# Encoder layer on eight cores: ring loads moved ahead of the decay loads, queries projected ahead of the output gate

## The edit

In the forward pass: TILE_PLAN has the queries' slot (qa) ahead of the output gate's (gr), and TensorE projects in that order. SyncE issues two slots of the next tile's ring ahead of the load of the saved queries (X1) that waits for the end of the down projection. ScalarE applies the gate's SiLU behind logarithm and exponentials. VectorE rotates two blocks of queries between centring and decayed keys, two between the decays. TensorE waits for the folded keys M0 and M1 at the matmuls that read them. In the backward pass the transposes of the rotated keys, and their copy on ScalarE, move behind the next tile's forget projection. At the start, identity and constants are loaded apart, and memsets move behind the first norms.

```diff
-TILE_SLOTS = ((("fzf", 4096), ("gr", 4096), ("qa", 4096)) + ...
+TILE_SLOTS = ((("fzf", 4096), ("qa", 4096), ("gr", 4096)) + ...
-TILE_PLAN = (["fzf", "gr", "qa"] + ...
+TILE_PLAN = (["fzf", "qa", "gr"] + ...
@@ TensorE
+    def k_tr(s):
+        ps = begin(DENSE, "kT", s)[:, :].bitcast(BF16)
+        for i in range(4):
+            pe.wait_ge(*M.at("krope", s, i))
+            ins = pe.transpose(ps[:, i * 128:(i + 1) * 128], M.qtok[:, s % 2, i * 128:(i + 1) * 128], M.identb[:])
+        ins.then_inc(M.full("kT", s), 1)
...
             rows(M.wring[:, 0, :], hd, nTk, T, DENSE, ("fz", s, hd))
         if s:
+            k_tr(s - 1)
             kt_tr(s - 1)
             chunk_in(s - 1, 0)
...
-        ps = begin(DENSE, "kT", s)[:, :].bitcast(BF16)
-        for i in range(4):
-            pe.wait_ge(*M.at("krope", s, i))
-            ins = pe.transpose(ps[:, i * 128:(i + 1) * 128], M.qtok[:, s % 2, i * 128:(i + 1) * 128], M.identb[:])
-        ins.then_inc(M.full("kT", s), 1)
...
+        n, wt = weights("qa")
+        for b in range(4):
+            toks(lambda k: nT[:, k, b * 128:(b + 1) * 128], wt, 512, ALL8, ("qa", t, b))
+        left(n, "qa", t, 3)
         n, wt = weights("gr")
         for hd in range(4):
             rows(wt, hd, nTk, T, ALL8, ("gr", t, hd))
         left(n, "gr", t, 3)
-        n, wt = weights("qa")
-        for b in range(4):
-            toks(lambda k: nT[:, k, b * 128:(b + 1) * 128], wt, 512, ALL8, ("qa", t, b))
-        left(n, "qa", t, 3)
...
         n1, wo1 = weights("wo1")
-        m0, M0 = weights("M0")
-        m1, M1 = weights("M1")
...
         tr(("n2", t, 1), ALL8)
+        m0, M0 = weights("M0")
+        m1, M1 = weights("M1")
+        mem_w = (M0, M1)
         mem_s(0)
@@ ScalarE
+    def k_evict(s):
+        act.wait_ge(*M.full_at("kT", s))
+        tok0 = (NT - 1 - s) * T
+        act.copy(M.KT[:, tok0:tok0 + T], M.ps("kT", s)[:, :].bitcast(BF16)[:, 0:512]).then_inc(M.evicted("kT", s), 1)
...
         if s:
+            k_evict(s - 1)
             s16(s - 1, 0)
...
-        for hd in range(4):
-            act.wait_ge(*M.full_at("gr", t, hd))
-            act.activation(X1[:, OG0 + hd, :], M.ps("gr", t, hd)[:, :], AF.Silu).then_inc(M.evicted("gr", t, hd), 1)
         if t == 0:
             act.wait_ge(*M.at("vo_st0"))
         for hd in range(4):
             log_f(q, hd)
         exps(q)
+        for hd in range(4):
+            act.wait_ge(*M.full_at("gr", t, hd))
+            act.activation(X1[:, OG0 + hd, :], M.ps("gr", t, hd)[:, :], AF.Silu).then_inc(M.evicted("gr", t, hd), 1)
@@ VectorE
-        for hd in range(4):
-            scan(q, hd)
-        centre(q)
-        for hd in range(4):
-            decayed(q, hd)
-        for b in range(4):
+        def q_rope(b):
             dve.wait_ge(*M.full_at("qa", t, b))
...
+        for hd in range(4):
+            scan(q, hd)
+        centre(q)
+        q_rope(0)
+        q_rope(1)
+        for hd in range(4):
+            decayed(q, hd)
+            if hd < 2:
+                q_rope(2 + hd)
         ktok_evict(q)
@@ SyncE, end of forward tile t
             sp.dma_start(out=M.PF[:, 0:4, :], in_=M.ob_d[t + 1]).then_inc(M.landing("ob_ld", t + 1), 16)
-            ring_to(b0 + np_)
+            ring_to(b0 + np_ + 2)
             sp.wait_ge(*M.at(f"sq_st{(NT - 2 - t) % 2}", NT - 2 - t))
             for b in range(4):
                 sp.wait_ge(*M.full_at("dn", t, 1, b))
             sp.dma_start(out=M.X1[:, 4:8, :], in_=M.sqs_d[t + 1]).then_inc(M.landing("sq_ld", t + 1), 16)
```

More of the change, by code:

```diff
@@ L29 @@
                ("wqt0", 4096), ("wqt1", 4096), ("wmo0", 4096), ("wmo1", 4096))
-TILE_SLOTS = ((("fzf", 4096), ("gr", 4096), ("qa", 4096)) + tuple((f"mg{j}", 3072) for j in range(8))
+TILE_SLOTS = ((("fzf", 4096), ("qa", 4096), ("gr", 4096)) + tuple((f"mg{j}", 3072) for j in range(8))
               + (("wo0", 4096), ("wo1", 4096)) + tuple((f"up{j}", 4096) for j in range(JF // 2))
@@ L35 @@
 MEM_SLOTS = ("M0", "M1", "VO0", "VO1")
-TILE_PLAN = (["fzf", "gr", "qa"] + [f"mg{j}" for j in range(8)] + ["wo0", "wo1"] + list(MEM_SLOTS)
+TILE_PLAN = (["fzf", "qa", "gr"] + [f"mg{j}" for j in range(8)] + ["wo0", "wo1"] + list(MEM_SLOTS)
              + [f"up{j}" for j in range(JF // 2)] + [f"dn{h}{c}" for h in range(2) for c in range(3)])
@@ L522, in pe_program @@
     normed("nm", 0, 2)
+    k_tr(q)
     kt_tr(q)
@@ L681, in mem_s @@
             pe.wait_ge(*M.evicted_at("tr", "n2", t, b))
-            for hp, wt in ((0, M0), (1, M1)):
+            for hp, wt in enumerate(mem_w):
                 toks(lambda k: nT[:, k, b * 128:(b + 1) * 128], wt, 512, ALL8, ("ms", t, b, hp))
@@ L831, in x_square @@
         square(("n1", s, b), M.H[:, b, :])
-    act.wait_ge(*M.at("const"))
+    def k_evict(s):
+        act.wait_ge(*M.full_at("kT", s))
+        tok0 = (NT - 1 - s) * T
+        act.copy(M.KT[:, tok0:tok0 + T], M.ps("kT", s)[:, :].bitcast(BF16)[:, 0:512]).then_inc(M.evicted("kT", s), 1)
     for b in range(4):
         x_square(0, b)
+    act.wait_ge(*M.at("const"))
     act.wait_ge(*M.at("lb_d"))
@@ L901, in act_program @@
         exps(s)
-        act.wait_ge(*M.full_at("kT", s))
-        tok0 = (NT - 1 - s) * T
-        act.copy(M.KT[:, tok0:tok0 + T], M.ps("kT", s)[:, :].bitcast(BF16)[:, 0:512]).then_inc(M.evicted("kT", s), 1)
     q = NT - 1
@@ L908, in act_program @@
     VmT = M.P[:, 4:8, :].rearrange("p a t -> p (a t)")
+    k_evict(q)
     s16(q, 0)
@@ L1183, in rope @@
         return ins, t1, PF[:, 5, 256:256 + 16 * nh].rearrange("p (h c) -> p h c", c=16), dv[:, :, 0:16]
+    dve.wait_ge(*M.at("ident_ld"))
+    dve.tensor_copy(M.identb[:], M.cs("ident")).then_inc(M.event("identb"), 1)
+    dve.wait_ge(*M.at("gain_ld0"))
+    for b in range(4):
+        scaled(("n1", 0, b), M.H[:, b, :], M.G[:, GMIX, :])
     dve.wait_ge(*M.at("con_ld"))
-    dve.tensor_copy(M.identb[:], M.cs("ident")).then_inc(M.event("identb"), 1)
     dve.tensor_copy(M.bandb[:, 0, :], M.cs("band_prev"))
     dve.tensor_copy(M.bandb[:, 1, :], M.cs("band_next"))
-    dve.wait_ge(*M.at("gain_ld0"))
     dve.wait_ge(*M.at("const"))
-    for b in range(4):
-        scaled(("n1", 0, b), M.H[:, b, :], M.G[:, GMIX, :])
     dve.wait_ge(*M.at("par_ld"))
@@ L1503, in pool_program @@
     pool.memset(M.sm[:, 48:49], EPS)
[L1504 to L1508, removed]
+    pool.memset(M.sm[:, 49:50], -0.5).then_inc(M.event("half"), 1)
+    pool.wait_ge(*M.at("half"))
     for i, (name, L) in enumerate(P1_SLOTS):
@@ L1513, in pool_program @@
         rstd(("n1", 0, b))
+    pool.memset(M.onesV[:], 1.0 / 128)
+    pool.memset(M.carry[:], 0.0)
+    pool.memset(M.U[:], 0.0)
+    pool.memset(M.V[:], 1.0).then_inc(M.event("const"), 1)
     casts = 0
@@ L1574, in x_rows @@
         return M.x_d[r0:r0 + 128, :]
+    ident = slice(CON_AT["ident"][0], CON_AT["ident"][0] + 128)
     sp.dma_start(out=M.H[:, 0, :], in_=x_rows(0, 0)).then_inc(M.landing("x_ld0", "x", 0), 16)
-    sp.dma_start(out=M.con[:], in_=M.con_d).then_inc(M.landing("con_ld"), 16)
     sp.dma_start(out=M.G[:, GMIX, :], in_=M.gain_d[GMIX:GMIX + 1, :].partition_broadcast(128)).then_inc(M.landing("gain_ld0"), 16)
+    sp.dma_start(out=M.con[:, ident], in_=M.con_d[:, ident]).then_inc(M.landing("ident_ld"), 16)
     for b in range(1, 4):
         sp.dma_start(out=M.H[:, b, :], in_=x_rows(0, b)).then_inc(M.landing(f"x_ld{b}", "x", 0), 16)
+    rest = CON_AT["ident"][0]
+    sp.dma_start(out=M.con[:, 0:rest], in_=M.con_d[:, 0:rest]).then_inc(M.landing("con_ld"), 16)
+    sp.dma_start(out=M.con[:, rest + 128:NCON], in_=M.con_d[:, rest + 128:NCON]).then_inc(M.landing("con_ld"), 16)
     sp.dma_start(out=M.par[:], in_=M.par_d).then_inc(M.landing("par_ld"), 16)
```

## The program it belongs to

```python
proj = n @ w_in
q_r, fz_f, fz_b, i_r, g_r, q_a, k_a, v_a, gate_r, gate_a = jnp.split(proj, SPLIT_IDX, axis=-1)
k_f, lf_f = forget(fz_f, lb_fwd)              # 1 - f and log f, f = lb + (1 - lb) * sigmoid(z)
k_b, lf_b = forget(fz_b, lb_bwd)
o = gla_chunkwise(qh, k_f, lf_f, vh) + backward(gla_chunkwise(qh, k_b, lf_b, vh))
o = rms_norm_per_head(o) * jax.nn.silu(g_r)
y_rec = o @ w_br_rec
y_att = window_gqa_sink(partial_rotary(q_a), partial_rotary(k_a), v_a, sink) @ w_br_att
h = h + (sigmoid(gate_r) * y_rec + sigmoid(gate_a) * y_att) @ w_mix_out
h = h + memory_cross_attention(rms_norm(h, norm_mem[l]), mem_n, ...)
h = h + conv_ffn(rms_norm(h, norm_ffn[l]), ...)
```

## Where the time went without the edit

| | |
|---|---|
| median of 3 runs | 3140.93 us (3138.72 to 3142.62) |
| profiled execution | 3136.43 us, span of the slowest core 3134.9 us |
| TensorE matmul busy | 2590.2 us (83%) |
| VectorE busy | 1645.0 us (52%) |
| ScalarE busy | 1262.8 us (40%) |
| chain that ended last | PE 71%; DVE 9%; issue 7%; DMA 6%; ACT 5%; POOL 1% |
| mean granted TensorE clock | 0.873 of full speed on the slowest core |

### Profiler output for the unedited kernel

One profiled execution on the slowest core, in us unless ns is written; L12 is line 12 of the kernel. 1 busy time (PEld: TensorE's weight loads), 2 busy tenths in 40 slices (PEclk: granted clock), 3 DMA queues, 4 the chain that ended last, 5 costly groups with the idle time before them and its releaser, 6 DMA issues.

```text
span 3134.9 us, 45693 instructions; the slowest of 8 cores (3115.2 to 3134.9 us)
## 1 busy us (share of the span) xinstructions
PE 2590.2 (83%) x13737; PEld 1263.9 (40%) x13960; DVE 1645.0 (52%) x3563; ACT 1262.8 (40%) x2182; POOL 159.1 (5%) x347
## 2 busy tenths in 40 slices
PE   3778788688968896979698979897889788987988
PEld 1344445334434443434343434343444344433443
DVE  1666665545545464546354735463646264626463
ACT  3556655434233433433243324332433243324331
POOL 1111010000000000000000000000000000000000
PEclk9888888789978898789878986999799969996999
DMA  8777878622442244134513351335133503450332
GB/s 184 144 157 156 165 154 156 205 95 108 155 161 84 106 159 171 56 120 146 196 41 135 131 211 41 133 133 211 35 134 139 212 22 127 148 187 25 138 135 89
DMA packets 68359, 415.74 MB, mean 133 GB/s; under 512 B 8071, under 2 KB 8071, under 8 KB 37020
## 3 DMA queue, kind: packets, MB, share of 16 engines
q1 hardware_dynamic: 59356, 355.11, 31.9%
q0 software_dynamic: 8768, 57.71, 10.8%
HBM read 407.48 MB, written 75.03 MB: 154 GB/s over the span
## 4 chain that ended last, share of the span: by engine, by line
PE 71%; DVE 9%; issue 7%; DMA 6%; ACT 5%; POOL 1%; DVEq 0%; SPq 0%; ACTq 0%; POOLq 0%
PE ps L405 39%; PE ps L412 10%; PE ps L750 10%; PE ps L602 2%; DMA sb_wring<-wscr 2%; PE ps L475 2%; PE ps L473 2%; DMA sb_wring<-mscr 2%; PE ps L617 1%; PE ps L460 1%; ACT sb_HG L800 1%; DMA sb_H<-x 1%; PE ps L420 1%; DVE sb_H L1377 1%; PE ps L449 1%
## 5 line engine op out<-in xcount | busy, mean ns | idle before, releaser
L405 PE MATMUL ps<-sb_nT,sb_wring 128*128 128x512 bf16 (+1 forms) x4873 | 1148.7, 394 | 110.5 <-DMA sb_wring<-wscr 72.1
L405 PEld LDWEIGHTS ps<-sb_nT,sb_wring 128*128 128x128 bf16 x4992 | 502.6, 102 | 726.6 <-issue 210.3
L784 ACT ACTIVATE sb_ntok<-sb_H 128x1024 bf16<-128x1024 f32 x130 | 137.5, 1058 | 538.4 <-DVE sb_H L1470 271.1
L750 PE MATMUL ps<-sb_wring,sb_X 128*128 128x512 bf16 x1376 | 304.4, 379 | 1.7
L1047 ACT ACTIVATE sb_PF<-ps,sb_par 128x512 f32<-128x512 f32 x176 | 136.8, 777 | 392.3 <-PE ps L405 389.9
L412 PE MATMUL ps<-sb_wring,sb_nT 128*128 128x512 bf16 (+1 forms) x1241 | 280.0, 378 | 7.6 <-ACT sb_nT L789 5.4
L1443 DVE SCALAR_TENSOR_TENSOR sb_PF<-ps,sb_par,sb_PF 128x511 f32<-128x511 f32 x176 | 131.9, 750 | 196.9 <-ACT sb_PF L1047 196.9
L750 PEld LDWEIGHTS ps<-sb_wring,sb_X 128*128 128x128 bf16 x1408 | 137.3, 98 | 167.2 <-issue 2.2
L1076 DVE SCALAR_TENSOR_TENSOR sb_ntok<-sb_H,sb_ss,sb_G 128x1024 bf16<-128x1024 f32 x96 | 123.0, 1282 | 153.1 <-POOL sb_ss L1495 142.9
L1085 DVE TENSOR_TENSOR_SCAN sb_HG<-sb_con,sb_HG 128x512 f32<-128x512 f32 x64 | 78.2, 1223 | 215.4 <-ACT sb_HG L800 215.3
L1493 POOL TENSOR_SCALAR sb_ss<-sb_ss 128x1 f32<-128x1 f32 x131 | 38.6, 295 | 2874.7 <-ACT sb_ntok L784 2874.6
(11 more groups left out here) (161 smaller groups left out, 3264.2 us busy)
## 6 DMA issues: line engine op xcount, KB each, us to landing
sb_wring<-wscr SPq DMA_DIRECT2D x160, 1024.0 KB, 5.0
sb_wring<-wscr SPq DMA_DIRECT2D x80, 768.0 KB, 5.5
sb_H<-x SPq DMA_DIRECT2D x64, 512.0 KB, 10.1
sb_wring<-mscr SPq DMA_DIRECT2D x32, 1024.0 KB, 5.5
wscr<-wall POOLq DMA_DIRECT2D x20, 1024.0 KB, 16.8
out<-sb_H POOLq DMA_DIRECT2D x32, 512.0 KB, 14.4
sb_wring<-wall POOLq DMA_DIRECT2D x11, 1024.0 KB, 12.2
ntscr<-sb_nT SPq DMA_DIRECT2D x8, 1024.0 KB, 14.9
```

What stands on the lines that cost most here:

```text
L405: ins = pe.matmul(ps[:, 0:N], wt[:, o:o + 128], rhs(k), start=(k == 0), stop=(k == nk - 1))
L750: ins = pe.matmul(ps[b][:, :], X1[:, jf, b * 128:(b + 1) * 128], wt[:, (jf % 8) * 512:(jf % 8 + 1) * 512], start=(jf == 0), stop=(jf == JF ...
L784: act.activation(M.ntok[:, i % 2, :], src, AF.Square, scale=1.0 / 32, accum_out=M.ss[:, i % 8:i % 8 + 1]).then_inc(M.event("sq", *nid), 1)
```

## Timing with the edit

Change in run time: -6.5%.

| | before | after |
|---|---|---|
| median | 3141.77 us (4 runs) | 2944.91 us (4 runs) |
| ratio of the runs, 95% interval | | 0.9347 (0.9278 to 0.9417) |
| profiled execution, its slowest core | 3136.43, 3134.9 us | 2956.56, 2955.0 us |
| span of core 5 in the profiled execution | 3115.2 us | 2917.9 us |
| TensorE matmul busy, slowest core | 2590.2 us (83%) | 2603.0 us (88%) |

About 6.5% faster, some 200 us.

A forecast was written before the change was run, and what follows sets the result against it. TensorE, 83% busy, was taken to bound the kernel. Gains of 119 (seven forward tiles), 8 (first tile), 34 (folded keys), 15 (backward) and zero (start) make 3140.9 - 176 = 2965 us, range 2920 to 3015.

The forecast's parts named there:

- The ring load at a tile's start: Start of each forward tile: the 7.86 us wait for the first ring slot goes; part of 17 us a tile, 119 for seven.
- The feared collision with the other loads: Forward tile: moved loads collide with state and residual loads, the 8 us wait moves to the gate's slot; with late SiLU, 3160.
- The serial chain ahead of attention: Forward tile, ScalarE: logarithm no longer behind the gate's SiLU, starts near 1527.8, not 1545.56; first tile gains 8 us by this alone.
- The chain keeps its length.: Forward tile, logarithm to query transposes: stays 22.2 us, since query rotations stay inside it on VectorE; TensorE still idles about 9.
- The late SiLU's price: Forward tile, SiLU behind the exponentials: one more table load, 1.28 us, ahead of the transposes' banks; 17 us taken, not 18.
- The folded keys: Forward tile, output projection: 6.4 us wait shrinks to about 2.2 for the last merged block; 8 x 4.2 = 34 us.
- The backward pass and the start: Backward key transposes' 46.1 us wait, filled with forget projection, mostly brings the decayed keys' wait forward: 15 us; start counted zero.

## Looking back

### Why the prediction was right, and where its terms were off

The change made the kernel about 6.5% faster (ratio 0.9347, 0.9278 to 0.9417), and the forecast was 2965 us (2920 to 3015) from a sum of 176 us. The main cause is that three standstills of TensorE in every forward tile were shortened, each by taking a wait out of the way of work that did not need it. Done alone in the kernel before, the early ring loads gave about 65 us (0.9792), the later wait for the folded keys 55 us (0.9824), the reordering ahead of attention 54 us (0.9827). Together that is 174 us, and with the some 20 us of the backward pass 194, against 205 by the whole change's ratio (183 to 227 by its interval). Within this, the parts add up: each takes away a different standstill. The forecast was 29 us short, and 21 of these are one term, the folded keys.

- *The ring load at a tile's start.* The prediction took it from the path whole, and with it let the forget projection run at 0.219 us a matmul. Right: with these loads alone the wait of 6.7 us was gone on core 5, and the 96 matmuls behind it took 20.9 us in place of 23.0, their granted clock 1.00 where it had been 0.75 for 8.5 us. The feared collision with the other loads hardly came, though the DMA engines were 96% busy there: mainly the stage ahead of the output projection took some 7 us more over the eight tiles (476.9 to 484.1, mean of all cores).

- *The serial chain ahead of attention.* The prediction said that the logarithm waited on ScalarE behind the gate's SiLU, and so for the gate's projection, and would start 8 us behind the forget projection. Right: it starts 7.8 us behind it on core 5. With the SiLU put back in the new kernel it starts 21.6 us behind it, and 114 to 119 us of the gain are lost. The SiLU's move alone, in the old order of projections, gave 33 us of the 54. By subtraction the other 21 belong to projecting the queries ahead of the gate and rotating them before the decays are done; 16 of them are seen between the forget projection and the first attention-value matmul, the rest was not located.

- *"The chain keeps its length."* Wrong in its parts. The 22.2 us that the prediction took from the logarithm to the query transposes end at the second half of these; the first half came 20.7 us behind the logarithm before (1545.56 to 1566.30), and 18.3 after (1439.29 to 1457.62). The first two rotations no longer stand behind the decays: on core 5 they are done at 1443.5 in the tile looked at (the fourth), and what holds the transposes until 1446.9 is the SiLU. TensorE stood still for 5.2 us there, not for the 9 that were forecast. But the stretch from the transposes to the first attention-value matmul grew from 64.0 to 76.8 us over eight tiles, for a reason told under the next point, and the two errors partly cancel; that this term of the sum came out is in part luck. From the end of one down projection to the next tile's attention-value matmul, core 5 gained 16.4 us (51.4 to 35.0, mean of seven) and core 2 gained 18.8 (53.8 to 35.0), where 17 had been counted.

- *The late SiLU's price.* One table load more ahead of the transposes' banks was expected, and is there. ScalarE's timeline of that tile after, on core 5:

```profile
1443.57 0.21 ACT L817 ACTIVATE sb_gam<-sb_lg 128x32 f32<-128x32 f32 x1
1443.80 1.28 ACT L956 ACT_TABLE_LOAD   x1
1445.09 2.06 ACT L956 ACTIVATE sb_X<-ps 128x512 bf16<-128x512 f32 x4
1448.02 1.01 ACT L959 COPY sb_X<-ps 128x1024 bf16<-128x1024 bf16 x1 [0.86 <-PE ps L595]
...
1452.52 1.28 ACT L968 ACT_TABLE_LOAD   x1 [2.28 <-PE ps L606]
1453.82 1.57 ACT L968 ACTIVATE sb_P<-ps 128x512 bf16<-128x512 f32 x3
```

The load and the four SiLUs stand between the last exponential and the query copies (L959); the transposes wait for them, 37.2 us over the eight tiles. A second load (L968), for the exponential of attention, was not foreseen: the decays' exponential used to leave its table in place, and before the change the exponential of attention followed the scores at once:

```profile
1551.90 1.58 ACT L959 ACTIVATE sb_P<-ps 128x512 bf16<-128x512 f32 x3 [0.82 <-PE ps L602]
```

This load was not hidden: ScalarE first waits 2.28 us for the scores and loads only then. From the first score matmul to the first attention-value matmul the eight tiles of core 5 take 34.2 us, before 23.5. That is 10.7 of the 12.8 us by which the stretch behind the transposes grew, and eight loads take 10.2. With the SiLU put back in the new kernel the load is gone, and the same matmuls are 24.6 us apart. The Trainium skill, "ScalarE: Activation LUTs", section "What ACT_TABLE_LOAD costs", gives about 1283 ns for a load and a further 1380 ns of drain. The trace has the 1.28 us, and no gap for a drain: the SiLU starts 1.29 us behind the load's start, and the load 0.02 us behind the exponential before it.

- *The folded keys.* The step counted 4.2 us a tile, 34 in all, for the wait alone. This is the term that was sized too small: with that wait moved alone the kernel gained about 55 us. The wait itself shrank by 39.2 us (56.7 to 17.5). The missing term is the clock behind it: in the first 10 us of the output projection TensorE did 35 matmuls at a granted clock of 0.74 before and 47 at 1.00 with this wait moved alone. The stages from there to the end of the up projection take 15.7 us less over eight tiles with this wait moved alone (14.6 with the whole change). The prediction priced the clock behind the ring wait and forgot it here.

- *The backward pass and the start.* The prediction counted 15 for the backward pass and nothing for the start. On average over all cores the first forward tile started at 563.3 us before, at 543.9 with the key transposes moved alone, and at 546.1 with the whole change: the backward pass gave 19, and the new order of loads at the start seems to have taken some 2 back. With it the first projection starts at 54.8 us, before at 52.1 (mean of all cores; the six traces with the old start have 52.1 to 53.0, the other one with the new start 55.6). The forecast said that the filled wait would mostly come back as the wait for the decayed keys. That is not what happened: this wait fell from 6.3 to 4.2 us on core 5, and 33.9 of the old 47.6 us came back as waits for PSUM banks that the rotation and the tanh free. All waits of the pass fell by 12 us. Which part of the gain goes with the higher clock (0.90 against 0.87) and which with the order was not separated.

### What to carry to other kernels

On an engine that works in program order, look at what stands ahead of the first step of a serial chain: here an activation that nobody needed for another 70 us (in the chain before, the logarithm starts at 1545.6 and VectorE first reads the SiLU's result at 1615.3) tied the logarithm to an unrelated projection. A wait belongs at the instruction that reads the data, and a load belongs ahead of every wait on its queue that it does not depend on. When a standstill of TensorE is priced, the slower clock of the matmuls behind it has to be added: here 2.1 us behind a wait of 6.7, and 1.8 us behind one of about 7. An activation that moves in between others can bring two table loads and not one, and the second costs its whole 1.28 us where it stands behind the wait that the chain goes through.

### What the runs showed of the hardware

The granted clock in the attention stretch of core 5, before and after:

```profile
1554.30:1585.20 30.90, 30.90 (x247) 17.96 (x248) 25.38 (x68) 16.15 (x31) 0.00 (x0) 0.51 0.01 2
```

```profile
1456.20:1487.50 31.30, 31.30 (x247) 18.29 (x248) 25.49 (x68) 16.05 (x31) 0.00 (x0) 0.50 0.01 2
```

TensorE counts as busy for the whole of it and yet gets 1.2 GHz. The standstill ahead of it shrank from 14.5 to 5.2 us, and nothing changed: the stretch is not faster for the shorter gap ahead. What keeps the clock down there was not tried.
